# Gate rows of an mLSTM mixer: grouped f32 products in place of split f32r ones, and their steps moved between engines

### What does this kernel compute?

```python
h = _rms_norm(x, W['norm_mix_pre'][i])            # x * rsqrt(mean(x*x)) * w
z = h @ W['w_in'][i]                              # 1024 -> 2824
u_pool, q, k, v, o, ig, fg, gu, gv = jnp.split(z, cuts, axis=-1)   # ig, fg: 4 columns each
...
ig_t = ig + W['mlstm_b_i'][i]
lf_t = jax.nn.log_sigmoid(fg + W['mlstm_b_f'][i])
...
b = jnp.cumsum(lf, axis=1)
dmat = b[:, :, None, :] - b[:, None, :, :] + ig[:, None, :, :]     # causal
g = b + m[:, None, :]
m_t = jnp.maximum(g, jnp.max(dmat, axis=2))
wts = jnp.exp(dmat - m_t[:, :, None, :]) * einsum(q, k)
inter = jnp.exp(g - m_t)
```

### What does the change do?

The gate products read x in f32 itself, not the split, rounded `h`. The norm's weights, one for each row of the gate weights, are multiplied into these on VectorE (`gwx`); ScalarE's rounding of them (`gwh`) and their rest (`gwl`) fall away. The four products of a chunk (input or forget gate, first or second half of the tokens) write four groups of 32 partitions of one bank, each with 32 weight columns. There were 48 products of 128 columns in f32r for a layer, and there are 32 of 32 columns in f32. VectorE evicts the four groups one by one.

ScalarE's activations on the gate rows stand in step 1, behind the rounding of one more slab of weights. All sums of the rows are VectorE's, in step 2, beside the scans and behind the eviction of slab 2; GpSimd has none of them, only the store.

```diff
-GW = 36
+GATES_BY = (0, 8)
+GW = 64
...
-        gwf = sb("gwf", [P, DC * GW + 92])
-        gwh = sb("gwh", [P, DC * GW + 92], f32r)
-        gwl = sb("gwl", [P, DC * GW + 92], f32r)
+        gwf = sb("gwf", [P, DC * GW])
+        gwx = sb("gwx", [P, DC * GW])
...  GpSimd
-                pool.wait_ge(gate_act, 2 * L + 1)
-                pool.tensor_scalar(rows[:, R_F], rows[:, R_F], 0.0, None, ALU.min)
-                pool.drain()
-                pool.tensor_tensor(rows[:, R_F], rows[:, R_F], rows[:, R_EM], ALU.subtract)
-                pool.drain()
-                pool.memset(rows[:, R_A], 0.0)
-                pool.tensor_tensor(tsm[:, :], rows[:, R_F, SEQ:TOK], m0[:, L, :], ALU.add).then_inc(gate_pool, 1)
                 pool.wait_ge(gate_scan, L + 1)
-                pool.tensor_tensor(rows[:, R_A, 0:SEQ], rows[:, R_IG, 0:SEQ], rows[:, R_G, 0:SEQ], ALU.subtract)
-                pool.tensor_tensor(rows[:, R_A, SEQ:TOK], rows[:, R_IG, SEQ:TOK], rows[:, R_M, SEQ:TOK], ALU.subtract)
-                pool.drain()
-                pool.tensor_tensor(rows[:, R_G, 0:SEQ], rows[:, R_G, 0:SEQ], rows[:, R_M, 0:SEQ], ALU.subtract)
-                pool.tensor_tensor(rows[:, R_G, SEQ:TOK], tsm[:, :], rows[:, R_M, SEQ:TOK],
-                                   ALU.subtract).then_inc(gate_pool, 1)
-                pool.wait_ge(gate_pool, 2 * L + 2)
                 pool.dma_start(grows[L], rows[:, R_G, 0:SEQ]).then_inc(g_st, 16)
...  TensorE
                 def gates_of():
-                    pe.wait_ge(gw_lo, L + 1)
+                    pe.wait_ge(gw_ok, L + 1)
                     for k in range(DC):
-                        gk = slice(k * GW, k * GW + P)
-                        for a in range(2):
-                            o = aux[:, 2 + a, 0:HALF]
-                            mm(o, gwh[:, gk], two(h_hi[:, k])[:, a], k == 0, False)
-                            mm(o, gwh[:, gk], two(h_lo[:, k])[:, a], False, False)
-                            last = mm(o, gwl[:, gk], two(h_hi[:, k])[:, a], False, k == DC - 1)
+                        for j in range(4):
+                            at = k * GW + 32 * (j // 2)
+                            last = mm(aux[32 * j:32 * (j + 1), 2, 0:HALF], gwx[:, at:at + 32], two(x[:, k])[:, j % 2], k == 0, k == DC - 1)
                     last.then_inc(gates, 1)
...  ScalarE
-                if n == 0:
+                if n == 1:
                     act.wait_ge(gates_in, L + 1)
...
                 if n == 3:
-                    act.wait_ge(gate_pool, 2 * L + 2)
+                    act.wait_ge(gate_scan, L + 1)
...
-                act.wait_ge(gw_in, 32 * (L + 1))
-                cp(gwh[:, :], gwf[:, :]).then_inc(gw_ok, 1)
...  VectorE
                 if n == 0:
                     dve.wait_ge(gates, L + 1)
-                    tt(two(rows[:, R_IG]), aux[0:H, 2:4, 0:HALF], two(rn[0:H]), ALU.mult)
-                    tt(two(rows[:, R_F]), aux[32:32 + H, 2:4, 0:HALF], two(rn[32:32 + H]), ALU.mult).then_inc(gates_in, 1)
-                if n == 1:
-                    dve.wait_ge(gate_pool, 2 * L + 1)
+                    for j in range(4):
+                        at = slice(32 * j, 32 * j + H)
+                        last = tt(two(rows[:, (R_IG, R_F)[j // 2]])[:, j % 2], aux[at, 2, 0:HALF], two(rn[at])[:, j % 2], ALU.mult)
+                    last.then_inc(gates_in, 1)
+                if n == 2:
+                    dve.wait_ge(gate_act, 2 * L + 1)
+                    if L == 0:
+                        dve.wait_ge(w_small, 16 * 22)
+                    nc.vector.memset(rows[:, R_A], 0.0)
+                    stt(rows[:, R_F], rows[:, R_F], 0.0, rows[:, R_EM], ALU.min, ALU.subtract)
+                    dve.drain()
+                    tt(tsm[:, :], rows[:, R_F, SEQ:TOK], m0[:, L, :], ALU.add)
                     nc.vector.tensor_tensor_scan(rows[:, R_G, 0:SEQ], rows[:, R_F, 0:SEQ], rows[:, R_A, 0:SEQ], 0.0, ALU.add, ALU.add)
                     nc.vector.tensor_tensor_scan(rows[:, R_M, 0:SEQ], rows[:, R_F, 0:SEQ], rows[:, R_IG, 0:SEQ], 0.0, ALU.add, ALU.max)
-                    tt(rows[:, R_M, SEQ:TOK], tsm[:, :], rows[:, R_IG, SEQ:TOK], ALU.max).then_inc(gate_scan, 1)
+                    dve.drain()
+                    tt(rows[:, R_M, SEQ:TOK], tsm[:, :], rows[:, R_IG, SEQ:TOK], ALU.max)
+                    tt(rows[:, R_A, 0:SEQ], rows[:, R_IG, 0:SEQ], rows[:, R_G, 0:SEQ], ALU.subtract)
+                    dve.drain()
+                    tt(rows[:, R_A, SEQ:TOK], rows[:, R_IG, SEQ:TOK], rows[:, R_M, SEQ:TOK], ALU.subtract)
+                    tt(rows[:, R_G, 0:SEQ], rows[:, R_G, 0:SEQ], rows[:, R_M, 0:SEQ], ALU.subtract)
+                    tt(rows[:, R_G, SEQ:TOK], tsm[:, :], rows[:, R_M, SEQ:TOK], ALU.subtract).then_inc(gate_scan, 1)
...
-                dve.wait_ge(gw_ok, L + 1)
-                tt(gwl[:, :], gwf[:, :], gwh[:, :].bitcast(f32), ALU.subtract).then_inc(gw_lo, 1)
+                dve.wait_ge(gw_in, 32 * (L + 1))
+                scaled = gwx[:, 0:DC * GW].rearrange("p (k n) -> p k n", n=GW)
+                tt(scaled, gwf[:, 0:DC * GW].rearrange("p (k n) -> p k n", n=GW),
+                   cols[:, GATES_BY[L]:GATES_BY[L] + DC].rearrange("p (k a) -> p k a", a=1).to_broadcast([P, DC, GW]), ALU.mult).then_inc(gw_ok, 1)
```

More of the change, by code:

```diff
@@ L421, in build @@
         ut_ready, x_dve, x_pool, ple_x = sem("ut_ready"), sem("x_dve"), sem("x_pool"), sem("ple_x")
-        gw_in, gw_ok, gw_lo = sem("gw_in"), sem("gw_ok"), sem("gw_lo")
+        gw_in, gw_ok = sem("gw_in"), sem("gw_ok")
         gates, gates_in = sem("gates"), sem("gates_in")
         sg_ok, gt_ok = sem("sg_ok"), sem("gt_ok")
-        gate_act, gate_pool, gate_scan = (sem(s) for s in ("gate_act", "gate_pool", "gate_scan"))
+        gate_act, gate_scan = sem("gate_act"), sem("gate_scan")
         lay_in = sem("lay_in")
```

### What does the profiler show before the change?

How to read it: one execution, slowest core, us unless ns; L and a number is a source line. 1 busy time by engine, 2 the same in 40 slices (tenths; PEclk the granted TensorE clock), 3 DMA queues, 4 the chain that set the end, 5 groups by cost and what they waited for, 6 DMA issues and landing times.

```text
span 1580.2 us, 30207 instructions
## 1 busy us (share of the span) xinstructions
PE 1536.9 (97%) x12502; PEld 1374.2 (87%) x12502; DVE 942.9 (60%) x1289; ACT 741.7 (47%) x1154; POOL 263.2 (17%) x318
## 2 busy tenths in 40 slices
PE   8999999999999999999999979999999999999988
PEld 7999999999999999899999967777777777776988
DVE  4688645443244434565787266777777677776464
ACT  5233643222122223443335367656666666666362
POOL 6664400000000000305661013000000000002010
PEclk9999999999999999999999979999999999999999
DMA  6467532223222322324763418878777786878312
GB/s 201 112 148 177 172 124 78 85 96 110 72 94 93 105 96 67 105 76 108 145 172 107 141 62 325 298 265 298 262 286 279 285 288 245 292 278 337 114 61 88
DMA packets 78238, 266.41 MB, mean 169 GB/s; under 512 B 10833, under 2 KB 11353, under 8 KB 78097
## 3 DMA queue, kind: packets, MB, share of 16 engines
q1 hardware_dynamic: 63072, 219.51, 41.3%
q0 software_dynamic: 15040, 45.13, 9.2%
HBM read 243.48 MB, written 21.35 MB: 168 GB/s over the span
## 4 chain that ended last, share of the span: by engine, by line
PE 84%; issue 6%; DVE 5%; ACT 2%; POOL 1%; DVEq 1%; DMA 0%; ACTq 0%; POOLq 0%; SPq 0%
PE lin L813 68%; PE aux L813 12%; DVE zreg L2093 1%; PE aux L1282 1%; DVE zreg L2096 1%; DVE h_lo L2096 1%; ACT h_hi L1519 1%; PE aux L1171 1%; DMA wreg<-in_w_in_slabs 0%; DVE region_y L2096 0%; DVE x L2093 0%; PE aux L1173 0%; PE lin L1128 0%; DVE wlo L2093 0%; PE aux L1218 0%
## 5 line engine op out<-in xcount | busy, mean ns | idle before, releaser
L813 PE MATMUL lin<-h_hi,whi 128*128 128x260 f32 x1616 | 427.4, 286 | 10.4 <-DVE zreg L2093 7.3
L813 PE MATMUL lin<-h_lo,whi 128*128 128x260 f32 x1616 | 420.8, 282 | 0.0
L813 PE MATMUL lin<-h_hi,wlo 128*128 128x260 f32 x1616 | 325.2, 283 | 0.0
L813 PEld LDWEIGHTS lin<-h_hi,whi 128*128 128x128 f32 x1616 | 305.0, 189 | 15.1 <-DVE wlo L2093 10.1
L813 PEld LDWEIGHTS lin<-h_lo,whi 128*128 128x128 f32 x1616 | 304.5, 188 | 0.5 <-issue 0.5
L2093 DVE TENSOR_TENSOR dw<-wreg,dw 128x1024 fp32r<-128x1024 f32 (+1 forms) x184 | 214.9, 1176 | 84.1 <-ACT dw L1519 80.3
L813 PEld LDWEIGHTS lin<-h_hi,wlo 128*128 128x128 f32 x1616 | 248.7, 188 | 0.0
L1519 ACT ACTIVATE dw<-wreg 128x1024 fp32r<-128x1024 f32 (+1 forms) x184 | 186.5, 1023 | 111.5 <-PE lin L813 105.9
L2093 DVE TENSOR_TENSOR wlo<-wreg,whi 128x1024 fp32r<-128x1024 f32 (+1 forms) x140 | 184.2, 1317 | 72.2 <-ACT whi L1519 72.2
L813 PE MATMUL lin<-dw,xg_hi 128*128 128x512 f32 (+1 forms) x768 | 209.1, 382 | 2.4 <-DVE xg_lo L2096 2.4
L1519 ACT ACTIVATE whi<-wreg 128x1024 fp32r<-128x1024 f32 (+1 forms) x140 | 151.5, 1085 | 85.1 <-DMA wreg<-in_w_in_slabs 33.4
(11 more groups left out here) (380 smaller groups left out, 2510.9 us busy)
## 6 DMA issues: line engine op xcount, KB each, us to landing
wreg<-in_moe_gate_up_wide SPq DMA_DIRECT2D x96, 512.0 KB, 6.0
wreg<-in_moe_w_down SPq DMA_DIRECT2D x56, 512.0 KB, 5.8
wreg<-in_w_in_slabs SPq DMA_DIRECT2D x44, 512.0 KB, 3.9
ring_more<-in_moe_gate_up_wide SPq DMA_DIRECT2D x32, 512.0 KB, 5.2
wreg<-in_moe_gate_up_rest SPq DMA_DIRECT2D x32, 384.0 KB, 5.9
ring_more<-in_moe_gate_up_rest SPq DMA_DIRECT2D x32, 384.0 KB, 5.3
wreg<-in_ffn_w_gate SPq DMA_DIRECT2D x22, 512.0 KB, 3.5
wreg<-in_ffn_w_up SPq DMA_DIRECT2D x22, 512.0 KB, 3.5
```

The source lines that it names most:

```text
L813: return nc.tensor.matmul(out, lhsT, rhs, start=start, stop=stop)
```

### How fast was the old version?

| | |
|---|---|
| time, median of 3 runs | 1582.32 us (1581.35 to 1583.51) |
| profiled execution: time, span | 1581.92 us, 1580.2 us |
| TensorE (PE) busy | 1536.9 us, 97% |
| VectorE (DVE) busy | 942.9 us, 60% |
| ScalarE (ACT) busy | 741.7 us, 47% |
| GpSimd (POOL) busy | 263.2 us, 17% |
| mean granted TensorE clock | 0.990 of full speed |
| chain that ended last | PE 84%, issue 6%, DVE 5%, ACT 2% |

### What happened to the run time?

Change in run time: -0.82%.

The changed kernel takes 1569.79 us (median of 4 runs, 1569.58 to 1570.21) against 1582.49 for the kernel before, a ratio of 0.9918 with a 95% interval of 0.9903 to 0.9934: 12.7 us faster.

The account below looks back on a forecast made before the run. TensorE, busy 97% of the span at nearly full clock, was taken as the bound. Gains of 2 x 2.6 - 0.4 + 6.5 = 11.3 us led to a forecast of 1571.2 us, between 1567.5 and 1577.0.

Parts of the forecast that it names:

- 2.6 us of products in each layer: Gate products at each layer's start: 32 f32 products take about 3.3 us where 48 took 5.95, 2.6 us less per layer.
- 6.5 us of waits: TensorE's waits for VectorE's evictions early in both layers vanish: 4.0 us in layer 0 and 2.5 in layer 1.
- 0.4 us given back: Layer 0: the next slab would start before the first eviction has freed its bank, costing 0.4 us.
- The first wait: Early slabs: with the rounding moved ahead, the second slab's eviction ends near 31.6 us, before TensorE wants the bank near 34.
- The second wait: Early slabs: VectorE is late because it waits 3.4 us for GpSimd's sums ahead of the scan; this wait should vanish.
- The place behind the eviction: VectorE's 5.5 us block, behind the third slab's eviction, lets the next eviction end near 44 us, margin 1.5 us.
- The way to the other side: VectorE's 5.5 us block delays splits, opening a wait of its length in both layers; old waits stay: 1588 us; slower 0.05.
- The rival that the earlier gate rows alone would have emptied the waits: Follow-up rival for the new products alone: earlier gate rows empty TensorE's early waits, 1571.5 us; no chance given.

### Why was the prediction right?

**The main cause.** TensorE no longer stands still in the early slabs of a layer (a slab is 128 output columns of the projection: ScalarE rounds its weights, VectorE splits off their rest and later evicts the finished slab). Before, it waited 1.64 and 2.36 us in layer 0 and 2.5 us in layer 1 for VectorE's evictions; after, it waits for none, and is busy for all of the 36 us from 24 to 60 where it had been busy for 32.0. With the new places and engines and the old 48 gate products, the kernel took 1575.36 us, 8.1 us less than the kernel before, run beside it. The new products alone gave 3.4 us. In the stretches of the two layers that the traces show it is 7.3 us against 2.0. So the larger part is the order and the engines of the steps, the smaller part the work of the products.

**The sum.** The forecast was 1571.2 us; its sum, 11.3 us off 1582.3, gives 1571.0. The sum had 2.6 us of products in each layer, 6.5 us of waits, and 0.4 us given back at a bank of PSUM that would not be free in time. The measured 1569.79 us, 12.7 less, lies in the range of 1567.5 to 1577.0. The terms in the trace: the stretch of the gate products fell from 5.95 to 3.65 us, but its first product came 0.28 us later behind the f32 products that sum the squares (1.84 us after their start, not 1.56), so 2.0 us a layer, not 2.6. The estimate came from products of the same shape in the experts, 1.6 us between the first and last start of 16. Its pace was right, for here the 32 products start within 3.3 us; it had left out that switch and the end of the last products. On the switch, the Trainium skill, TensorEngine Tiling (Array Packing), section Key Properties, says that changing the tiling mode, not just the tile, drains TensorE. The 0.28 us at the first 32-column product and a gap of 0.4 us in the weight loads before the next slab's are in line with that, though no run separates the switch from the rest of the change. The 0.4 us to be given back did not show: slab 2 starts at 27.93 us, right behind the last products of slab 1, with an eviction that ends at 27.78. From the first gate product to the output projection layer 0 fell from 153.7 to 147.1 us, and the stretch read in layer 1 from 200.1 to 195.2; less the 2.3 us by which the gate products shrank, the waits were worth 4.3 and 2.6 us, 6.9 in all. 2 x 2.0 + 6.9 = 10.9 us. That this is so near to 11.3 is in part luck: the products were put 1.2 us too high in the two layers, the waits and the bank together 0.8 too low.

**What stays open.** 12.7 - 10.9 = 1.8 us. The interval of the ratio runs from 10.4 to 15.4 us, so the sum is inside it. The two profiled executions lie only 11.7 us apart, which leaves 0.8 us to find in the traces. The kernel after is 0.4 us ahead at the start of layer 0. Between the layers it gains 1.3 us, at a place that the change does not touch: after the same idle of 1.64 us near the end of layer 0, the granted clock was 0.50 for 4 us before and 0.66 for 4 us after. It loses 0.9 us again in the routing of the experts. With ScalarE's activations first, or the sums on GpSimd, the clock after that idle was 1.00, so it differs from profile to profile; no cause in the change was shown for it.

**The first wait** was put down to ScalarE, which rounded the second slab's weights only after the gate activations. With nothing but that order put back the kernel took 1574.10 us, and TensorE waited 2.18 us in layer 0 and 1.54 in layer 1 for the same eviction; in the changed kernel it waits for none. That step held.

**The second wait** was put down to GpSimd's sums ahead of the scans. With only the sums put back on GpSimd the kernel took 1580.59 us: no eviction was late, since the scans stood behind it, but TensorE came to the transposes of the gate rows before the rows were ready and waited 3.47 and 2.06 us. GpSimd's trip with the scans took 13.8 us, VectorE's whole block 5.3 (5.5 forecast). So the new place already keeps the evictions in time, and it takes the engine to have the rows ready in time too; without it 9.8 of the 12.7 us are gone. GpSimd's sums in the old place, with the rounding moved, were not run. The Trainium skill, GPSIMD Engine Reference, section 4.1 Engine selection, sends elementwise sums on a tile to VectorE and calls GpSimd about twice as slow with two inputs. Here GpSimd's subtraction of 4 x 520 elements took 1.29 us, and the VectorE step that does the same and a minimum besides 0.62; the 3.28 us that GpSimd stood between two of its own dependent steps weighs more than that.

**The place behind the eviction** counts for little once engine and rounding are right: with VectorE's block one step earlier, ahead of the split and eviction for slab 4, the kernel took 1571.10 us, with one wait of 0.64 us in layer 0.

**The way to the other side**, that VectorE's longer block delays the splits and makes a new wait of its length in both layers, did not come: the split and eviction behind the block end at 42.9 us, 2.4 us before TensorE is through with slab 4 (1.5 forecast). The rival that the earlier gate rows alone would have emptied the waits fell too: with the new products alone the waits were 2.18 and 0.85 us in layer 0.

### What carries over to other kernels?

When one engine is nearly full, look for the few places where it stands, and follow the late engine's own program order from there: one rounding moved ahead of a dependent chain of activations gave about as much here (3.3 us) as fewer products did (3.4 alone). Small rows that hop between engines can cost more than their arithmetic: of the 13.8 us over GpSimd its own steps were 7.8 and its idle time between two of them 3.3, and VectorE did all of it in 5.3. A block behind the work that others wait for can be longer than that engine's part was before, 5.3 us in place of 2.4 of scans, and still be free. And an earlier arrival is worth less where the next thing waited for hangs on the same chain: with faster products alone the first wait of layer 0 was 0.5 us longer.

### What was not expected of the hardware?

A wait of TensorE can cost about twice its length. In layer 0 a wait of 3.47 us with the sums on GpSimd was followed by a granted clock of 0.50, the lower of its levels (1.2 GHz in place of 2.4), from 50 to 56 us, and the layer was 6.8 us longer; one of 2.06 us in layer 1 of that kernel was followed by 0.50 from 730 to 732 us, and the layer was 3.7 us longer. A wait of 2.18 us with ScalarE's activations first was followed by 0.53 from 37 to 40 us, and the layer was 3.9 us longer. The length alone does not decide it: the waits of the kernel before, 1.64 and 2.36 us in the same place, left the granted clock at 1.00, and so did one of 1.54 us in layer 1 with the activations first; but an idle of 1.64 us near the end of layer 0 was followed by 0.50 in the kernel before. Nor does such a stretch always cost time: with the new products alone a wait of 2.18 us was followed by 0.66 from 37 to 41 us, but TensorE then waited 0.85 us again for the next eviction, so the slower products only shortened that wait. The sum by waits alone came out near for this change, and was too small for the two kernels here that added waits of 2 us and more.

GpSimd stood 3.28 us in layer 0 and 2.5 us in layer 1 between its first step on the gate rows and the second, which reads what the first wrote, with no other engine named as the cause; VectorE has about 0.1 us between such steps in its block (36.92 to 37.00 us). Two later pairs of GpSimd's steps in the same rows, with the same instruction to drain between them, have 0.1 to 0.2 us. Why the first pair takes so long stays open.
